# Recurrent heads: chunks of 64 tokens in place of 128

## The diff under test

The recurrent layer works in eight chunks of 64 tokens. The level of span 64 is gone; `AT` has half the columns, with two chunks of 64 tokens on the two halves of the partitions. Products of keys by values and of values by scores contract over 64 rows and are cut in pieces of 32 output columns, so that each uses a 64 x 32 part of TensorE; queries by states use 128 x 32 parts. Odd chunks go to another bank than even ones. All levels are computed in one visit (t = 1), and both transposes in one (t = 6), with the ScalarE copy of the keys moved there too. The state chain on VectorE has seven links in place of three. Table builders for the masks follow the chunk size (not shown).

```diff
-CH = 128
+CH = 64
 NCH = TP // CH
-SPANS = (64, 32, 16, 8)
+SPANS = (32, 16, 8)
+LEVELS = len(SPANS)
...
+def chunks(ap):
+
+    return ap.rearrange("p (n a s) -> p n a s", a=2, s=CH)
+
+
+def out_chunks(banks):
+
+    return banks[:, :, 0:TP // 2].rearrange("p a (n s) -> p n a s", s=CH)
...
-                    AT = sb("AT", [P, TP], F32, b)
+                    AT = sb("AT", [P, TP // 2], F32, b)
...
-                    vt = sb("vt", [P, NCH, P], F32, b)
+                    vt = sb("vt", [P, NBLK, P], F32, b)
...
-                    kt = sb("kt", [P, NCH, P], F32, b)
+                    kt = sb("kt", [P, NBLK, P], F32, b)
...
-        A = [bank(f"aux{i}") for i in range(4)]
+        A = [bank(f"aux{i}") for i in range(2)]
+        A23 = ctx.enter_context(nc.psum_tensor("aux23", [P, 2, 512], F32))
+        A += [A23[:, 0, :], A23[:, 1, :]]
...
+            def of_chunk(c):
+
+                return slice(CH * (c % 2), CH * (c % 2) + CH)
+
             def levels(hd, which):
 
-                b = (1, 2, 3, 0, 1)[which]
-                lhs, rhs = (E2, E1) if which == 0 else (lev[which - 1], lev[which - 1])
-                for c in range(NCH):
-                    cs = slice(c * CH, (c + 1) * CH)
-                    if which == 1:
-                        mm = pe.matmul(A[b][64 * (c % 2):64 * (c % 2) + 64, 64 * (c // 2):64 * (c // 2) + 64],
-                                       lhs[:, c * CH:c * CH + 64], lhs[:, c * CH + 64:(c + 1) * CH], start=True, stop=True)
-                    elif which == 2:
-                        for n in range(2):
-                            at, col = 32 * (2 * n + c % 2), c * CH + 64 * n
-                            mm = pe.matmul(A[b][at:at + 32, 32 * (c // 2):32 * (c // 2) + 32], lhs[:, col:col + 32],
-                                           lhs[:, col + 32:col + 64], start=True, stop=True)
-                    else:
-                        for n in range(4):
-                            rows, block = slice(32 * n, 32 * n + 32), slice(c * CH + 32 * n, c * CH + 32 * n + 32)
-                            out, moving = A[b][rows, block], rhs[:, block]
-                            if which:
-                                out = A[b][rows, c * 64 + 16 * n:c * 64 + 16 * n + 16]
-                                moving = later(moving, SPANS[which - 1])
-                            mm = pe.matmul(out, lhs[:, block], moving, start=True, stop=True)
+                if which == 1:
+                    for c in range(NCH):
+                        at, col, to = 32 * (c % 4), c * CH, 64 + 32 * (c // 4)
+                        mm = pe.matmul(A[3][at:at + 32, to:to + 32], lev[0][:, col:col + 32],
+                                       lev[0][:, col + 32:col + 64], start=True, stop=True)
+                else:
+                    for n in range(TP // 32):
+                        rows, block = slice(32 * (n % 4), 32 * (n % 4) + 32), slice(32 * n, 32 * n + 32)
+                        if which == 0:
+                            to, lhs, moving = 64 * (n // 4) + 32 * (n % 2), E2[:, block], E1[:, block]
+                        else:
+                            to, lhs = P * (which - 2) + 32 * (n // 4) + 16 * (n % 2), lev[which - 1][:, block]
+                            moving = later(lhs, SPANS[which - 1])
+                        mm = pe.matmul(A[1][rows, to:to + (16 if which else 32)], lhs, moving, start=True, stop=True)
                 mm.then_inc(C["al_done"], 1)
 
             def hgrn_tick(t, prev, cur):
@@ -728,38 +739,45 @@
                         pe.wait_ge(C["v_hi"], prev + 1)
                         pe.matmul(A[3][0:NB * TS, 0:NB * TS], E2[:, TP:T], E1[:, TP:T], start=True, stop=True
                                   ).then_inc(C["al_done"], 1)
-                        for c in range(NCH):
-                            mm = pe.matmul(A[0][:, c * P:(c + 1) * P], kt[:, c, :], vt[:, c, :], start=True, stop=True)
+                        for c, i in [(2 * n + a, i) for n in range(NBLK) for i in range(4) for a in range(2)]:
+                            n, to = c // 2, slice(c // 2 * P, (c // 2 + 1) * P)
+                            mm = pe.matmul(A[2 * (c % 2)][32 * i:32 * i + 32, to], kt[of_chunk(c), n, 32 * i:32 * i + 32],
+                                           vt[of_chunk(c), n, :], start=True, stop=True)
                         mm.then_inc(C["u_done"], 1)
                     if t == 1:
-                        pe.wait_ge(C["lev_ready"], 4 * prev + 4)
+                        pe.wait_ge(C["lev_ready"], LEVELS * prev + LEVELS)
                         pe.wait_ge(C["al_taken"], 4 * prev + 2)
-                        levels(prev, 1)
-                        levels(prev, 2)
-                    if t == 2:
+                        for which in range(1, 1 + LEVELS):
+                            levels(prev, which)
+                    if t == 3:
                         pe.wait_ge(C["st_ready"], prev + 1)
-                        levels(prev, 3)
-                        levels(prev, 4)
-                    if t == 3:
+                        pe.wait_ge(C["qG_ready"], prev + 1)
+                        pe.wait_ge(state0_in, 16 * prev + 16)
                         pe.wait_ge(C["al_copied"], prev + 1)
                         pe.wait_ge(C["al_taken"], 4 * prev + 4)
                         pe.wait_ge(C["vbd_ready"], prev + 1)
                         for z in range(2):
                             pe.matmul(A[z][:, :], kt_s[:], vbd[:, 4 * z:4 * z + 4, :], start=True, stop=True
                                       ).then_inc(C["us_done"], 1)
-                        pe.wait_ge(C["qG_ready"], prev + 1)
-                        pe.wait_ge(state0_in, 16 * prev + 16)
-                        for c in range(NCH):
-                            cs = slice(c * CH, (c + 1) * CH)
-                            mm = pe.matmul(A[3][:, cs], vt[:, c, :], AT[:, cs], start=True, stop=c == 0)
-                            if c:
-                                mm = pe.matmul(A[3][:, cs], Sst[:, c - 1, :], qG[:, cs], start=False, stop=True)
-                        pe.matmul(A[2][:, 0:NB * TS], vt_s[:], AT_s[:], start=True, stop=False,
+                        for n in range(NBLK):
+                            to = slice(n * CH, (n + 1) * CH)
+                            for i in range(4):
+                                for c in (2 * n, 2 * n + 1):
+                                    rows = of_chunk(c)
+                                    pe.matmul(A[2 + c % 2][32 * i:32 * i + 32, to], vt[rows, n, 32 * i:32 * i + 32],
+                                              AT[rows, to], start=n == 0, stop=c == 0, skip_group_check=True)
+                        for c in range(1, NCH):
+                            to = c // 2 * CH
+                            for i in range(4):
+                                pe.matmul(A[2 + c % 2][32 * i:32 * i + 32, to:to + CH], Sst[:, c - 1, 32 * i:32 * i + 32],
+                                          qG[:, c * CH:(c + 1) * CH], start=False, stop=True, skip_group_check=True)
+                        pe.matmul(A[2][:, TP // 2:TP // 2 + NB * TS], vt_s[:], AT_s[:], start=False, stop=False,
                                   skip_group_check=True)
                         for b in range(NB):
                             for i in range(4):
                                 rows = slice(32 * i, 32 * i + 32)
-                                mm = pe.matmul(A[2][rows, b * TS:(b + 1) * TS], S0[:, b, rows],
+                                to = TP // 2 + b * TS
+                                mm = pe.matmul(A[2][rows, to:to + TS], S0[:, b, rows],
                                                qG[:, TP + b * TS:TP + (b + 1) * TS],
                                                start=False, stop=True, skip_group_check=True)
                         mm.then_inc(C["oc_done"], 1)
@@ -771,19 +789,19 @@
                                   ).then_inc(C["ostat_done"], 1)
                 if cur is not None:
 
-                    if t == (6 if prev is None else 5):
+                    if t == 6:
                         pe.wait_ge(C["kd_ready"], cur + 1)
                         if prev is not None:
                             pe.wait_ge(C["ors_ready"], prev + 1)
-                        for c in range(NCH):
-                            pe.transpose(A[0][:, c * P:(c + 1) * P], kd[:, c * CH:(c + 1) * CH], ident[:])
+                        for c in range(NBLK):
+                            pe.transpose(A[0][:, c * P:(c + 1) * P], kd[:, c * P:(c + 1) * P], ident[:])
                         pe.transpose(A[1][0:NB * TS, 0:P], kd[:, TP:T], ident[:]).then_inc(C["kdT_done"], 1)
...
                     if t == 6:
                         pe.wait_ge(evac, tile("in_c", 2) + 4 * cur)
                         if prev is not None:
                             pe.wait_ge(C["og_ready"], prev + 1)
-                        for c in range(NCH):
```

(82 more changed lines are left out.)

## The computation

```python
def gla_chunked(q, k, v, log_f, S0):
    C = math.gcd(HGRN_CHUNK, L)          # HGRN_CHUNK = 64
...
    causal = jnp.tril(jnp.ones((C, C), dtype=bool))
    def step(S, inp):
        qc, kc, vc, lc = inp
        G = jnp.cumsum(lc, axis=2)
        diff = G[:, :, :, None, :] - G[:, :, None, :, :]
        decay = jnp.exp(jnp.where(causal[:, :, None], diff, -jnp.inf))
        A = jnp.einsum('bhtd,bhsd,bhtsd->bhts', qc, kc, decay)
        o = jnp.einsum('bhts,bhse->bhte', A, vc) + jnp.einsum('bhtd,bhde->bhte', qc * jnp.exp(G), S)
        Gl = G[:, :, -1]
        S = jnp.exp(Gl)[..., None] * S + jnp.einsum('bhsd,bhse->bhde', kc * jnp.exp(Gl[:, :, None] - G), vc)
        return S, o
```

## Baseline

| | before |
|---|---|
| median of 3 runs | 1351.63 us (1350.78 to 1351.79) |
| the profiled execution's own time | 1351.06 us |
| its span in the profile | 1349.3 us |
| TensorE busy | 1320.3 us, 98% of the span |
| VectorE busy | 804.3 us, 60% |
| ScalarE busy | 599.5 us, 44% |
| mean granted clock of TensorE | 0.995 of full speed |
| projections (L427), share of the chain that ended last | 71% |
| one head's products of keys by values (L732), first start to the next operation's | 712.18 to 713.10 us |
| the projection pair ahead of the first level visit (L427), start | 715.93 us |
| one head's products of values by scores and queries by states (L754, L756), first start to the next operation's | 724.86 to 726.51 us |

### Its profile

How to read it: one execution, slowest core, us unless ns; L and a number is a source line. 1 busy time by engine, 2 the same in 40 slices (tenths; PEclk the granted TensorE clock), 3 DMA queues, 4 the chain that set the end, 5 groups by cost and what they waited for, 6 DMA issues and landing times.

```text
span 1349.3 us, 30279 instructions
## 1 busy us (share of the span) xinstructions
PE 1320.3 (98%) x11820; PEld 1289.4 (96%) x11820; DVE 804.3 (60%) x1456; ACT 599.5 (44%) x1231; POOL 183.6 (14%) x319
## 2 busy tenths in 40 slices
PE   9999999999999999997999999999999999999997
PEld 9988999999999999996999999999999999999996
DVE  5476476655656622248888888867565655652224
ACT  5367355333333322236666666655433333332221
POOL 0111121111111100001111111111111111120000
PEclk9999999999999999999999999999999999999998
DMA  8312331323322332213233333232122222332211
GB/s 288 115 48 64 95 97 44 94 79 92 93 81 90 107 108 86 75 49 95 96 101 103 95 95 95 95 107 84 48 94 81 90 80 91 99 120 87 86 43 67
DMA packets 39683, 123.39 MB, mean 91 GB/s; under 512 B 4232, under 2 KB 12040, under 8 KB 39496
## 3 DMA queue, kind: packets, MB, share of 16 engines
q1 hardware_dynamic: 35400, 111.92, 26.3%
q10 hardware_dynamic: 4048, 10.20, 2.2%
q0 software_dynamic: 176, 0.44, 0.1%
HBM read 113.98 MB, written 8.57 MB: 91 GB/s over the span
## 4 chain that ended last, share of the span: by engine, by line
PE 74%; DVE 10%; ACT 9%; issue 5%; ACTq 1%; POOL 1%; DMA 0%; DVEq 0%; SPq 0%; POOLq 0%
PE acc L427 71%; ACT w_hi L844 2%; DVE w_lo L1312 1%; ACT Snew L1264 1%; ACT lev L1256 1%; DVE x L1531 1%; DVE mix L1526 1%; DVE AT L1758 1%; DVE scratch L1810 1%; PE aux L584 0%; DVE Snew L1703 0%; ACT scratch L1200 0%; ACT lev L1255 0%; DMA raw<-in_w_in_ab 0%; ACT AT L1226 0%
## 5 line engine op out<-in xcount | busy, mean ns | idle before, releaser
L1312 DVE TENSOR_TENSOR w_lo<-raw,w_hi 128x512 fp32r<-128x512 f32 (+1 forms) x372 | 310.8, 839 | 340.7 <-ACT w_hi L844 340.3
L427 PE MATMUL acc<-h_hi,w_hi 128*128 128x272 f32 x2208 | 477.3, 294 | 5.2 <-DVE h_lo L1321 2.1
L427 PE MATMUL acc<-h_hi,w_lo 128*128 128x272 f32 x2208 | 465.8, 289 | 0.0
L427 PE MATMUL acc<-h_lo,w_hi 128*128 128x272 f32 x2208 | 464.3, 288 | 0.0
L427 PEld LDWEIGHTS acc<-h_hi,w_hi 128*128 128x128 f32 x2208 | 350.9, 189 | 16.5 <-issue 7.4
L844 ACT CAST w_hi<-raw 128x512 fp32r<-128x512 f32 (+1 forms) x372 | 236.3, 641 | 264.5 <-PE acc L427 258.6
L427 PEld LDWEIGHTS acc<-h_lo,w_hi 128*128 128x128 f32 x2208 | 351.0, 189 | 0.2
L427 PEld LDWEIGHTS acc<-h_hi,w_lo 128*128 128x128 f32 x2208 | 348.8, 189 | 0.0
L427 PE MATMUL acc<-g_hi,w_hi 128*128 128x272 f32 x704 | 153.3, 289 | 0.0
L427 PE MATMUL acc<-g_hi,w_lo 128*128 128x272 f32 x704 | 153.2, 289 | 0.0
L427 PE MATMUL acc<-g_lo,w_hi 128*128 128x272 f32 x704 | 152.6, 288 | 0.0
(11 more groups left out here) (252 smaller groups left out, 1362.8 us busy)
## 6 DMA issues: line engine op xcount, KB each, us to landing
raw<-in_w_up SPq DMA_DIRECT2D x88, 512.0 KB, 3.5
raw<-in_w_down SPq DMA_DIRECT2D x32, 704.0 KB, 4.1
raw<-in_w_in_c SPq DMA_DIRECT2D x32, 512.0 KB, 3.5
raw<-in_w_in_ab SPq DMA_DIRECT2D x18, 512.0 KB, 3.8
raw<-in_w_out_ab SPq DMA_DIRECT2D x8, 512.0 KB, 3.5
S<-in_state ACTq DMA_DIRECT2D x8, 512.0 KB, 3.5
o_ss<-Snew ACTq DMA_DIRECT2D x8, 512.0 KB, 2.6
raw<-in_w_out_c SPq DMA_DIRECT2D x8, 512.0 KB, 3.5
```

The source lines that it names most:

```text
L427: mm = pe.matmul(acc[out][:, t, 0:H], w[slot][:, wc], mv[:, kk_, t * H:(t + 1) * H], start=start and k == 0 and q == 0, stop=stop and k == ...
L1312: dve.tensor_tensor(w_lo[slot][:, to], raw[n % 4][:, cols], w_hi[slot][:, to], ALU.subtract).then_inc(lo_ready, 1)
```

## Timing with the edit

Run time went up by 0.56%.

| | before | after |
|---|---|---|
| median | 1351.35 us (5 runs) | 1358.48 us (5 runs, 1358.26 to 1359.65) |
| ratio, with its 95% interval | | 1.0056 [1.0045, 1.0067] |
| span of the profiled execution | 1349.3 us | 1356.5 us |
| TensorE busy | 1320.3 us, 98% | 1319.4 us, 97% |
| one turn of the head loop, between two starts of the sample-key product (724.32 to 757.34; 725.76 to 759.66) | 33.02 us | 33.90 us |

A forecast was written before the change was run, and what follows sets the result against it. TensorE was taken to bound the kernel; savings of 0.58 (levels), 0.1 (transposes), 0.1 (keys by values) and 0.15 (values and states) make 0.93 us a head, 7.5 us in eight: 1344.1 us, range 1340.0 to 1350.5.

The forecast's parts named there:

- The frame: In the recurrent heads TensorE is always busy, so only work taken from its stream shows, eight times over, unless waits appear.
- the late key copy: ScalarE's 1 us key copy moves behind the last unit's transposes, leaving the next head's first visit about half a microsecond.
- room for the state chain: VectorE's state chain gets four more links, 1.4 us, but has until TensorE's fourth visit.
- the levels: TensorE's level visits: dropping span 64 saves 0.39 us, joining two visits saves edges of 0.09 and 0.10; together 0.58 a head.
- the small products: TensorE's 64-row, 32-column products: keys by values save 0.1 us a head, values by scores and state products together 0.15.
- Joining the two transposes: On TensorE, putting both transposes in one visit saves an edge, about 0.1 us a head.
- The sum, without waits: Savings on TensorE's stream: 0.58 + 0.1 + 0.1 + 0.15, 0.93 us a head, 7.5 us in eight heads.
- The rival that was named: Row halves of TensorE's small products run one after the other: 0.4 us a head lost, 1355 us; slower overall given 0.08.

## Afterwards

### Why the prediction was wrong

The change made the kernel 0.56% slower (1351.35 to 1358.48 us) where 1344.1 us was forecast. **The main cause is the key copy on ScalarE, which was moved one tick later together with the transposes of the keys and VectorE's low part of them.** With that move alone undone the kernel took 1351.35 us, and with that move alone made in the kernel before it took 1358.04 us: 7.1 us won back and 6.75 us lost (against 1351.29 us for the kernel before beside it), by two opposite edits. That of the three parts the copy counts is read from ScalarE's rows and was not tried by itself.

In what follows, a turn is one round of the head loop, and a visit is a place where TensorE leaves the projections for the recurrence. The first visit makes the diagonal scores and keys by values, the second the levels, and the fourth (the third is empty after the change) starts with the sample-key product and makes values by scores and queries by states.

**The frame: TensorE's stream sets the time unless a new wait appears.** This half held, and the wait was the point. TensorE was 98% busy, but each turn of the head loop had a second path of nearly the same length through ScalarE and VectorE. The sign of it stood in the trace before: a wait of about 0.25 us at the fourth visit, in five heads, 1.4 us in total, which the profile put down to "issue". It ended 0.1 us after VectorE's last score copy (724.22 and 724.32 us). Here a small wait that came back in nearly every turn meant that the two paths were about equal, and not that one had room.

**Step that failed: the late key copy.** The prediction looked only at its direct reader, the next head's first visit of TensorE, found about half a microsecond of room, and allowed "some tenths a head" as a possibility; the sum took nothing for it. In the middle heads that reader indeed did not wait for the keys. But ScalarE's rows follow one another in the order of the program: in the changed kernel the copy of 1.09 us held up the cast of the next weights, the scaling of the sample states and the cast after it, which started 2.54 us after TensorE's first visit, and 1.48 us with the copy put back. VectorE waits for that cast, and behind it lie the state chain, the evacuation of a projection from its accumulator, ScalarE's sigmoid on it, another cast and the last score copies. Nearly the whole microsecond came out at the other end: a turn of 33.90 us against 32.91. In the last head the direct reader waited as well, 1.56 us for the keys, and TensorE's granted clock was at 0.53 and 0.61 in the 4 us behind, about 1.7 us more by estimate. Both fell away with the copy put back. But with the late copy put into the kernel before, TensorE waited as long in the last head (1.66 and 0.46 us), and the clock stayed at 1.00. So the late copy does not always bring the fall of the clock, and why it fell here stays open; those 6.75 us were lost without it.

**Step that failed: room for the state chain.** The state chain on VectorE is a row of state updates, each from the one before, seven in place of three. The prediction gave the four links more (1.4 us) until the fourth visit, as TensorE reads the states only there. But the chain stands in VectorE's order ahead of the evacuation that starts ScalarE's sigmoid. In the kernel before, four links more made a turn 1.54 us longer, their full length. In the changed kernel most of this was hidden, as the same path became shorter elsewhere. Two exponentials of the dropped level left ScalarE, and the step from the weight cast to the scaling of the sample states fell from 1.14 to 0.52 us (710.47 to 711.61 before, 712.15 to 712.67 after). The score copies on VectorE fell from 0.72, 0.42 and 0.40 us to 0.43, 0.27 and 0.27, and two of ScalarE's score copies (0.51 us) went: from the weight split ahead of the chain to the last score copy the path took 9.63 us before and 10.04 after, only 0.41 more in spite of the chain. The trace adds up: 1.06 for the key copy, less 0.62, and 0.41 are 0.85 us, and the turn grew by 0.88. With the key copy back, the turn is 32.91 us where 33.02 was before. So the chain was not the loss of 7 us; it is what used up the gain on the side path. Moving it behind the evacuation, with the key copy left late, brought 2.8 us (1355.65 us).

**Term that held: the levels.** 0.58 us a head was forecast from the dropped level and one edge less (an edge is the time lost in stepping from the projections to a visit and back), and TensorE's stream shows 0.67 (1.71 to 1.04 us).

**Terms of the wrong sign: the small products.** For keys by values 0.1 us was to be won and 0.16 was lost (0.92 to 1.08). For values and states 0.15 was to be won (its own 0.7 and 0.75 against 1.65 make 0.20) and 0.05 was lost (1.65 to 1.70: 0.79 for the values by scores, 0.91 for the states). The two row halves did overlap, as argued: one after the other the keys by values would have needed about 1.8 us, by an estimate of twice the 0.92 before. What was missed is that 64 records did not run at the 11 ns each of the smallest products but at 17 ns with 128 columns and 12 ns with 64. A further 0.12 us, for which the prediction had no term, went into the step from the sample-key product to the small tiles: 0.66 us from its start to theirs (725.76 to 726.42), where 0.54 went before to products of full width (724.32 to 724.86). The Trainium skill, "TensorEngine Tiling (Array Packing)", Key Properties, says that a change of the tiling mode drains TensorE; this difference agrees with it, though no run isolated it. Joining the two transposes won 0.02 us (0.57 + 0.55 to 1.10), not 0.1.

**The sum, without waits.** Of 0.93 us a head, TensorE's stream gave about 0.3. By its rows it is 0.34: 0.67 for the levels, less 0.16 and 0.05 for the products and 0.12 for the step to the small tiles. By the turns less their waits it is 0.30: 33.02 - 0.25, 32.77 us, before, and 33.90 - 1.43, 32.47 us, after. With the chain moved behind the evacuation and the key copy put back, TensorE hardly waits, the turn is 32.58 us, 0.44 below the kernel before (most of the short wait that was there before went as well), and the whole kernel takes 1350.33 us, which the interval does not tell from before. So even with no new wait the forecast of 7.5 us would have been missed. Of the 2.3 us won in five turns, 1.5 were lost again in the first head and behind the last one's sample-key product; 1.1 us of waits there, ahead of the sample-state products, stay unexplained.

**The rival that was named** (row halves one after the other, 1355 us) came nearer to the time by accident and was wrong, as the halves did overlap. That the small tiles caused the loss is ruled out too: pieces of full width in their place cost TensorE 1.0 us a head more at the fourth visit, and the turn grew by only 0.08 us, as the wait shrank from 1.43 to 0.45.

### What to carry to other kernels

If the busiest engine meets a short wait in every turn of a loop, a second path of equal length may be closing there, as here. Follow it back through the other engines' rows before counting on a gain, since an operation added on it can cost its full length, whoever reads its result (here 1.0 us a turn for 1.09 of copy, and 1.54 for four links of 0.38). A moved operation has to be judged by what stands behind it in its engine's order, and not only by its reader. To join small pieces of work in one visit saves only edges and steps between them: here 0.02 us for the transposes and 0.28 for the levels (0.67 less the 0.39 of the dropped one). For its 0.02 us the joining of the transposes bunched 1.1 us of copies in front of a weight cast.

### What the hardware showed

- Full-width products that stream 64 columns were no shorter than those of 128: the states in full width took 1.70 us for 14 records of 128 x 64, 0.121 us each, and the records with 128 columns (values and states of the kernel before) started 0.22 us apart for two, 0.11 each. Cut in 32-column pieces the same 64-column work took 0.91 us. For keys by values, with 128 columns, the cut brought nothing (1.08 and 1.09 us).
- Small records were issued much closer together than their length says: 64 of 4 columns in 0.69 us, 11 ns apart, 64 of 64 x 32 tiles with 64 columns 12 ns apart.
- The granted clock fell to about half speed, its lower level of 1.2 GHz, for some microseconds at single places: in the changed kernel's last head after 2.1 us of waits (0.53 and 0.61 in two stretches of 2 us), and in the full-width kernel in the middle of a loop turn (0.50 from 832 to 838 us), where the turns around it had the same waits, 0.45 to 0.49 us, at full clock. In the kernel before with the late key copy it stayed at 1.00 after 2.1 us of waits at the same place. The Trainium skill, "TensorE: Matmul & The Clock Gate", Part 1, says that the default state is throttled and activity releases it; a fall behind waits, as in the first case, agrees with that, while the second and the third show that the length of the waits alone does not tell whether it comes.
